# Input stage of an encoder kernel: first loads in turns, x stored behind them, VectorE taking part of the copies and evictions

## What was changed

SyncE issues its first loads without waiting for the first parameter loads, in another order, and spreads the eight loads of modulation weights over the loop over the tiles of x. The four stores of `xT` come after the last load of x. From the fifth tile of x on, VectorE copies the second half of each transposed tile, between parts of its preparation. In layer 0, VectorE evicts the odd tiles of the `zs` projection, as it already does in layer 1. The diff is cut: the waits of the other engines (`pe_zs`, `pe_state`, `sp_zs`, `sp_save`, `act_rms_sq`) are changed to name the engine that now makes each copy.

```diff
+        def x_copied(P, n, cg):
+            if n >= 4 and cg == 1:
+                P.wait_ge(a_dve, "xcp", n)
+            else:
+                P.wait_ge(x_cp, n, cg)
...
@@ pe_program
             for l in range(DEPTH):
-                P.wait_ge(pv_in, l)
+                P.wait_ge(pv_in, DEPTH - 1)
...
@@ act_zs
-            for j in (0, 1, 2, 3) if l == 0 else (0, 2):
+            for j in (0, 2):
...
@@ act_first
-                    for cg in range(2):
+                    for cg in range(2 if n < 4 else 1):
...
@@ dve_first
-            for s in range(7):
-                dve_prep(P, 0, 0, s)
-            for u in range(6):
-                dve_angle(P, u)
+            before = {0: 4, 4: 5, 8: 6, 11: 7, 13: 8, 15: 9, 17: 10, 19: 11, 21: 12, 23: 13, 25: 14, 27: 15}
+            parts = itertools.chain.from_iterable(dve_prep_parts(P, 0, 0, s) for s in range(7))
+            for k in range(29):
+                n = before.get(k)
+                if n is not None:
+                    if n >= 10:
+                        dve_angle(P, n - 10)
+                    P.wait_ge(x_tr, n, 1)
+                    dve.tensor_copy(out=B.xT[:, 4:8, n * 128:(n + 1) * 128], in_=banks[2 + (n * 2 + 1) % 3].rearrange("p (c t) -> p c t", c=4)).then_inc(a_dve.sem, a_dve.mark("xcp", n))
+                next(parts)
...
             for tt in range(4):
                 dve_rms(P, 0, 0, tt, B.s_rms[0])
+                if tt > 0:
+                    dve_zs(P, 0, tt - 1)
+            dve_zs(P, 0, 3)
...
@@ sp_program
                 sp.dma_start(out=B.pvt[l][0:32, 1, :], in_=Wd[l]["pv"][128:160, :]).then_inc(pv_in.sem, pv_in.mark(l))
-                P.wait_ge(pv_in, l)
-            sp.dma_start(out=B.cbt[0:8, :], in_=cb_d).then_inc(cb_in.sem, cb_in.mark(0))
-            sp.dma_start(out=B.ssc, in_=Wd[0]["ssc"].rearrange("p (i n) -> p i n", i=3)).then_inc(sc_in.sem, sc_in.mark(0))
-            sp.dma_start(out=B.ssd, in_=Wd[0]["ssd"]).then_inc(sd_in.sem, sd_in.mark(0))
-            sp_prep_in(P, 0, 0)
+                if l == 0:
+                    sp.dma_start(out=B.cbt[0:8, :], in_=cb_d).then_inc(cb_in.sem, cb_in.mark(0))
+                    sp.dma_start(out=B.ssc, in_=Wd[0]["ssc"].rearrange("p (i n) -> p i n", i=3)).then_inc(sc_in.sem, sc_in.mark(0))
             for n in range(20):
...
-                if n == 2:
-                    for i in range(4):
-                        mod_weights(P, i)
-                if 5 <= n < 13 and n % 2 == 1:
-                    mod_weights(P, (n - 5) // 2 + 4)
+                if n == 1:
+                    sp_prep_in(P, 0, 0)
+                    sp.dma_start(out=B.ssd, in_=Wd[0]["ssd"]).then_inc(sd_in.sem, sd_in.mark(0))
+                if n in (1, 2, 4, 6, 8, 10, 12, 13):
+                    mod_weights(P, (1, 2, 4, 6, 8, 10, 12, 13).index(n))
                 for s in steps_at(n - 2):
                     if s < 7:
                         sp_prep(P, 0, 0, s)
-                if n >= 7 and n % 4 == 3:
-                    sp_save(P, 0, n // 4 - 1)
+                if n >= 16:
+                    sp_save(P, 0, n - 16)
```

More of the change, by code:

```diff
@@ L681, in pe_zs @@
                 if i >= 3:
-                    P.wait_ge(p_act if i % 2 == 1 or l == 0 else p_dve, l, "zs", i - 3)
+                    P.wait_ge(p_act if i % 2 == 1 else p_dve, l, "zs", i - 3)
                 for kc in range(8):
@@ L697, in pe_first @@
                         if no >= 3:
-                            P.wait_ge(x_cp, (no - 3) // 2, (no - 3) % 2)
+                            x_copied(P, (no - 3) // 2, (no - 3) % 2)
                         else:
@@ L813, in pe_state @@
                 P.wait_ge(a_k, 0, 3)
-                P.wait_ge(p_act, 0, "zs", 15)
+                P.wait_ge(p_dve, 0, "zs", 15)
             for v in range(2):
@@ L1085, in act_first @@
                 if n in (4, 8, 12):
-                    P.wait_ge(x_cp, n - 1, 1)
+                    x_copied(P, n - 1, 0)
+                    x_copied(P, n - 1, 1)
                     act_rms_sq(P, 0, 0, n // 4 - 1, R)
@@ L1101, in act_first @@
                 if tt == 0:
-                    P.wait_ge(x_cp, 15, 1)
+                    x_copied(P, 15, 0)
+                    x_copied(P, 15, 1)
                     act_rms_sq(P, 0, 0, 3, R)
@@ L2301, in sp_save @@
             if l == 0:
-                P.wait_ge(x_cp, tt * 4 + 3, 1)
+                P.wait_ge(x_cp, tt * 4 + 3, 1 if tt == 0 else 0)
+                x_copied(P, tt * 4 + 3, 1)
             sl = slice(tt * 512, (tt + 1) * 512)
@@ L2307, in sp_zs @@
             for j in range(4):
-                P.wait_ge(p_act if j % 2 == 0 or l == 0 else p_dve, l, "zs", 12 + j)
+                P.wait_ge(p_act if j % 2 == 0 else p_dve, l, "zs", 12 + j)
                 P.e.dma_start(out=zs_d[j * 8:(j + 1) * 8].rearrange("g h i k -> (g h) (i k)"), in_=B.zt[l][:, j].rearrange("p i k -> p (i k)")).then_inc(zs_out.sem, zs_out.mark(l, j))
```

## What the kernel has to compute

```python
cond = jax.nn.silu(c)
for l in range(2):
    mod = cond @ ada_w[l] + ada_b[l]              # 6 vectors of 1024
    sh1, sc1, g1, sh2, sc2, g2 = split(mod, 6)
    h = rmsnorm(x, norm1_g[l]) * (1 + sc1) + sh1
    z = h @ w_in[l]
    zp, zs, zr, zg, zm = split(z)                 # zs: input of the state-space branch
    yb = ssm_mixer(zs, lam, log_dt, b, c, ...)    # its matrices come from the parameters
    ...                                           # three more branches, gates, merge
    x = x + g1 * (merged @ w_out[l])
    x = x + g2 * (relu(h2 @ w_ff1[l]) ** 2 @ w_ff2[l])   # h2: second rmsnorm
return rmsnorm(x, final_g)
```

## Baseline

| what | value |
|---|---|
| time, median of 3 runs | 2659.86 us (2657.98 to 2660.93) |
| the profiled execution | 2657.59 us |
| its span, slowest core | 2656.0 us |
| spans of the 8 cores | 2641.0 to 2656.0 us |
| mean granted TensorE clock of that core | 0.953 |
| TensorE busy, share of the span | 90% |
| VectorE, ScalarE, GpSimd busy | 61%, 45%, 13% |

### One profiled run, no edit

One profiled execution on the slowest core, in us unless ns is written; L12 is line 12 of the kernel. 1 busy time (PEld: TensorE's weight loads), 2 busy tenths in 40 slices (PEclk: granted clock), 3 DMA queues, 4 the chain that ended last, 5 costly groups with the idle time before them and its releaser, 6 DMA issues.

```text
span 2656.0 us, 36294 instructions; the slowest of 8 cores (2641.0 to 2656.0 us)
## 1 busy us (share of the span) xinstructions
PE 2381.4 (90%) x11773; PEld 1127.5 (42%) x11773; DVE 1614.5 (61%) x2192; ACT 1198.4 (45%) x1678; POOL 339.5 (13%) x552
## 2 busy tenths in 40 slices
PE   3466888999999999999995789899999999999998
PEld 2222445444444444444442345444444444444544
DVE  5369584788987575666553366377887653343333
ACT  3757545656652332442225455576664232143031
POOL 1234011221112000000000001021111200000000
PEclk8778879999999999999997899999999999999999
DMA  9745665554445646355657655344435543444551
GB/s 250 230 89 153 151 174 106 115 160 101 107 97 152 149 92 118 70 114 106 108 111 187 134 146 138 85 104 117 95 71 141 98 135 72 76 73 90 127 103 64
DMA packets 179767, 319.36 MB, mean 120 GB/s; under 512 B 43832, under 2 KB 95872, under 8 KB 175488
## 3 DMA queue, kind: packets, MB, share of 16 engines
q0 software_dynamic: 62864, 160.20, 31.8%
q1 hardware_dynamic: 114416, 152.65, 20.0%
q10 hardware_dynamic: 2304, 4.20, 0.5%
HBM read 359.60 MB, written 70.35 MB: 162 GB/s over the span
## 4 chain that ended last, share of the span: by engine, by line
PE 71%; DVE 9%; DMA 6%; ACT 6%; issue 5%; SPq 2%; DVEq 0%; POOL 0%; ACTq 0%; POOLq 0%
PE ps L1021 16%; PE ps L1003 15%; PE ps L917 14%; PE ps L933 6%; PE ps L901 4%; PE ps L966 4%; DMA arena<-x 2%; PE ps L774 2%; PE ps L684 1%; DVE arena L1796 1%; PE ps L905 1%; PE ps L896 1%; PE ps L796 1%; PE ps L631 1%; DVE arena L1482 1%
## 5 line engine op out<-in xcount | busy, mean ns | idle before, releaser
L917 PE MATMUL ps<-arena 128*128 128x512 bf16 x2048 | 485.6, 379 | 2.5 <-DMA arena<-wbr 2.5
L1003 PE MATMUL ps<-arena 128*128 128x512 bf16 x2048 | 447.2, 379 | 5.3 <-DMA arena<-wff 3.0
L1021 PE MATMUL ps<-arena 128*128 128x512 bf16 x2048 | 448.3, 378 | 0.1
L1436 ACT ACTIVATE arena<-ps 128x512 f32<-128x512 f32 x256 | 152.6, 598 | 406.2 <-PE ps L1003 383.4
L1003 PEld LDWEIGHTS ps<-arena 128*128 128x128 bf16 x2048 | 198.6, 97 | 246.5 <-issue 8.4
L917 PEld LDWEIGHTS ps<-arena 128*128 128x128 bf16 x2048 | 198.9, 98 | 241.5 <-issue 7.5
L2031 DVE SCALAR_TENSOR_TENSOR arena<-ps,arena 128x512 bf16<-128x512 f32 x256 | 176.9, 692 | 203.2 <-ACT arena L1436 193.8
L1021 PEld LDWEIGHTS ps<-arena 128*128 128x128 bf16 x2048 | 198.4, 97 | 236.7 <-issue 0.7
L1297 ACT ACTIVATE arena<-ps,arena 128x512 f32<-128x512 f32 x256 | 174.4, 688 | 255.9 <-PE ps L917 254.7
L933 PE MATMUL ps<-arena 128*128 128x512 bf16 x1024 | 263.8, 380 | 1.6 <-DMA arena<-yscr 1.6
L2047 DVE SCALAR_TENSOR_TENSOR arena<-ps,arena 128x512 f32<-128x512 f32 x128 | 96.3, 752 | 254.7 <-PE ps L1021 254.7
(11 more groups left out here) (224 smaller groups left out, 3156.3 us busy)
## 6 DMA issues: line engine op xcount, KB each, us to landing
arena<-adaw POOLq DMA_DIRECT2D x160, 256.0 KB, 4.3
arena<-wff POOLq DMA_DIRECT2D x32, 1024.0 KB, 11.5
arena<-wff POOLq DMA_DIRECT2D x64, 512.0 KB, 8.8
xscr<-arena SPq DMA_DIRECT2D x8, 2048.0 KB, 17.8
arena<-angscr SPq DMA_DIRECT2D x128, 128.0 KB, 5.5
arena<-wgate POOLq DMA_DIRECT2D x64, 256.0 KB, 3.9
arena<-xscr SPq DMA_DIRECT2D x16, 1024.0 KB, 6.7
arena<-win POOLq DMA_DIRECT2D x8, 1024.0 KB, 18.8
```

Source lines behind the costliest of these rows:

```text
L917: mm = pe.matmul(gate_bank(t), lhsT=B.wgb[w % 2][:, kc, :], rhs=B.hT[:, kc, tt * 512:(tt + 1) * 512], start=kc == 0, stop=kc == 7)
L1003: mm = pe.matmul(banks[2 + g % 3], lhsT=B.w1b[fi % 2][:, kc, fc % 4 * 128:(fc % 4 + 1) * 128], rhs=B.h2[:, kc, t2 * 512:(t2 + 1) * 512], s ...
L1021: mm = pe.matmul(banks[5 + o % 2], lhsT=w2[:, fc, :], rhs=B.f1[:, fc, t2 * 512:(t2 + 1) * 512], start=fc == 0, stop=fc == 15)
L1436: act.activation(out=B.fsq[g % 2], in_=banks[2 + g % 3], func=AF.Square).then_inc(f_act.sem, f_act.mark(l, g))
```

## Timing with the edit

Run time went down by 0.64%.

The changed kernel took 2642.6 us (median of 2640.78 and 2644.44 us) against 2659.7 us: 0.9936 of the time before, 95% interval 0.9912 to 0.9960, so about 17 us faster. Two further runs, in which one half of the chip ran TensorE at a lower clock, are left out. The profiled execution took 2644.44 us with a span of 2642.9 us on its slowest core.

A forecast was written before the change was run, and what follows sets the result against it. The prediction took DMA to bound the first 170 us: 27 us off the first normalised tile's start, 3 us saved in the projection, 3 us given back, 2659.9 - 27 - 3 + 3, about 2633, stated as 2636 us; range 2620 to 2653.

The forecast's parts named there:

- The stores behind the loads: First 170 us: two stores of x queued ahead of the last load of x were worth about 15 us.
- The angle stores: Front: the third store of x no longer delays the stores of angle tiles, worth about 5 to 8 us.
- The first loads in turns: Front: first loads no longer wait for one another, so parameter work and x start some 5 to 8 us earlier.
- Twelve copies of 0.6 us off ScalarE: Front: ScalarE loses twelve copies of 0.6 us, counted within the 27 us without its own figure.
- Two evictors in the projection save 3 us: `zs` projection of layer 0: VectorE and ScalarE sharing the evictions save about 3 us.
- VectorE's preparation of the second group, moved behind its own evictions, costs 3 us: Behind the projection: 4.9 us of VectorE preparation, before under ScalarE's last evictions, comes later; 3 us given back.
- The front's gain lasts to the end: After the front: what follows is in series, so the 27 us gained there should last to the end.
- The way to slower: Front: VectorE holds PSUM banks, transposes and loads of x stall, late preparation costs 5 us: 2665 us; slower 0.03.

## Review

### Why the prediction was right in direction and too large in size

The forecast was 2636 us, 24 us below before; measured were 2642.6 us, 17 us below. The main cause of the outcome is the place of the four 2 MB stores of x in SyncE's queue. With the stores alone put behind the last load of x, the kernel took 0.9920 of the time before (0.9881 to 0.9960), as much as the whole change gives (0.9936, 0.9912 to 0.9960); with the stores alone put back, the changed kernel took 0.9988 (0.9971 to 1.0006). Against the stores alone, all else in the change wins 7.3 us in the front and loses 7.3 us behind it. The front here is the stretch up to the start of VectorE's first normalised tile; times of stages are means of the eight cores of one execution, and two executions of the same front differed by up to 1.7 us.

- **The stores behind the loads, said to be worth 15 us directly and 5 to 8 us more through the angle stores.** The mechanism of the first term was right, and its size too: alone the edit brought TensorE's waits for x from 32.9 to 15.8 us, and the first normalised tile from 112.3 to 98.1 us, 14.2 us. The second term was not there to be added: with the stores moved the path goes through VectorE's preparation up to 65 us, and later through one angle store of 9.55 us, where the chain had one of 9.74 us before.
- **The angle stores, said to be delayed by the stores of x.** They are issued by ScalarE's queue, the stores of x by SyncE's, and yet they were slowed: the median of five to landing on the slowest core was 7.5 us before and 2.5 us with the stores of x alone put behind the loads, over the cores 6.8 to 7.6 and 2.2 to 4.9 us. By the Trainium skill, "DMA: Bandwidth & Descriptors", section "Issuing engines are not separate DMA queues", transfers of different issuing engines run on the same 16 DMA engines and interleave. The trace agrees. But the longest of the five stayed at 9.6 us with the stores moved (9.7 before), and it was this one that stood in the chain.
- **The first loads in turns, 5 to 8 us.** With stores behind and loads in turns, but ScalarE copying all of x, the first tile came at 93.7 us, 4.4 us earlier than with the stores alone. The two kernels also differ in who evicts the `zs` tiles, which comes later. The term was a little large. With the whole change TensorE's waits for x and modulation weights together are no shorter than with the stores alone moved (21.8 against 19.8 us); what the new order of the loads saves lies elsewhere, and the runs do not show where.
- **Twelve copies of 0.6 us off ScalarE, counted in without a price.** Undoing them, and with them the interleaving of VectorE's work, moved the first tile from 90.8 to 93.7 us: 2.9 us. The three parts make 14.2 + 4.4 + 2.9 = 21.5 us in the front, where the forecast was 27. That they add up proves nothing, as each is the step from one kernel to the next; counted in the changed kernel, the stores are worth 12.5 us (103.3 to 90.8).
- **Two evictors in the projection save 3 us.** This step failed in sign. From the first normalised tile to the last `zs` eviction it took 54.3 us before, 56.8 us with the change and 54.5 us with ScalarE evicting all again: the split cost 2.3 to 2.5 us. Added alone to the kernel before it cost 1.5 us (55.8). In the last quarter ScalarE's evictions had not been the limit; the last four, 0.60 us each, waited 1.13 us each for a product of TensorE. The timeline of ScalarE before (start us, busy us, idle before):

```profile
163.03 0.60 ACT L1071 ACTIVATE arena<-ps 128x512 bf16<-128x512 f32 x1 [1.13 <-PE ps L684]
```

  The timeline of TensorE in the last products, before and then after:

```profile
159.32 8.79 PE L684 MATMUL ps<-arena 128*128 128x512 bf16 x40 [1.77 <-ACT arena L1071]
```

```profile
137.99 1.87 PE L684 MATMUL ps<-arena 128*128 128x512 bf16 x4 [2.87 <-ACT arena L1077]
140.08 7.98 PE L684 MATMUL ps<-arena 128*128 128x512 bf16 x35 [0.22 <-issue]
```

  VectorE now waits for a product of the second quarter and evicts it before it normalises the last quarter, so ScalarE and TensorE get that quarter later; timeline of VectorE after:

```profile
129.51 0.69 DVE L1497 CAST arena<-ps 128x512 bf16<-128x512 f32 x1 [3.98 <-PE ps L684]
130.12 1.41 DVE L1490 SCALAR_TENSOR_TENSOR arena<-arena 128x512 f32<-128x512 f32 x2
```

  TensorE idles 2.87 us instead of 1.77, and its first product behind the gap ran at a lower granted clock: the stretches around it, before and then after, TensorE's operations only (third last column: granted clock).

```profile
159.00:163.00 4.00, 3.68 (x18) 1.69 (x19) 1.00 0.46 66
```

```profile
137.00:141.30 4.30, 3.09 (x9) 1.31 (x11) 0.60 0.26 34
```

  The granted clock of that stretch was 1.00 of full speed before the change and is 0.60 after it, most of it at the lower of the two levels, 1.2 GHz. On seven of the eight cores the last 40 matmuls (five products) now took 10.1 to 10.5 us, the first 3.3 us of them at a granted clock of 0.50 to 0.60; before, all eight cores took 8.79 us at 1.00. What decides whether the clock falls is not shown: two cores of the kernel before had idled 2.43 us ahead of these matmuls and one of the changed kernel 3.06 us, and all three ran them in 8.79 us.
- **VectorE's preparation of the second group, moved behind its own evictions, costs 3 us.** Right in kind, too small. The operations were read rightly as 4.9 us, and from the last `zs` eviction to the last preparation product it took 100.5 instead of 95.7 us: 4.8 us. The two microseconds between 4.9 and 3, for which no reason was given, were not saved. With ScalarE evicting all again it took 95.8 us.
- **The front's gain lasts to the end.** From the end of the preparation on it did: of 14.2 us there the profiled spans keep 12.5 us, and the timed ratio of 0.9936 is 17 us, with an interval of 11 to 23 us that holds both. Ahead of that point the split of the evictions had taken 7.3 of the front's 21.5 us.
- **The way to slower, that VectorE in program order holds PSUM banks and with them the transposes and loads, 2665 us.** VectorE's string does stand in the chain from 47 us on, but the transposes waited 6.9 us for ScalarE's copies, 4.1 us for x, and by the profile not once for a copy of VectorE.

At the end of the preparation the forecast had -27 - 3 + 3 = -27 us; measured were -21.5 + 2.5 + 4.8 = -14.2 us. So the steps that failed are the second term of the stores, counted on top of the first, and the price of the split, forecast as nothing in all and measured as 7.3 us; both erred to the same side, and the measured time still lies in the forecast range. The split of the evictions is the part that should have been left out: undone in the changed kernel, it gave a mean span 9.0 us shorter in one execution (2625.8 against 2634.8 us); added alone to the kernel before, it made that slower, 1.0025 of its time (1.0009 to 1.0042).

### What to carry to other kernels

When a stage is bound by loads, see which stores stand ahead of them in the same queue, and move those that nothing needs soon into a later stretch where DMA is idle; terms that come from the same freed transfers are not simply added, as after the first the path can move to the next engine, here VectorE. Before an eviction is shared out, ask whether the evicting engine or the producer sets the pace, and what the second engine was doing in that time: here VectorE had 4.9 us of work that had been hidden under ScalarE's evictions, and 4.8 us of it came back in the next stage.

### What the runs showed of the hardware that was not expected

GpSimd's operations on 128x256 tiles took 0.55 us at the least. Where VectorE ran operations on two 128x1024 tensors in memory one behind the other, they took 1.51 to 2.57 us (the kernel before, 171 to 199 us). In the front of the changed kernel their mean was 1.18 us, against 0.72 us when VectorE's preparation came first and ScalarE made all copies. By the Trainium skill, "GPSIMD Engine Reference", section "8. Key points", GpSimd shares its memory interfaces with VectorE and contends with VectorE's instructions of two such inputs. The rows agree. Leaving out three quarters of four of these tiles moved the first normalised tile by 1.8 us only, about as much as two executions of the same front differ by, so GpSimd was not the front's one limit.
